# Expert products of a hybrid decoder: four equal column groups, 32x32 transpositions on VectorE, slabs of 1.75 MB

### What does this kernel compute?

```python
D_MODEL, SEQ, N_EXPERTS, TOP_K = 1024, 256, 8, 2
D_FF_EXPERT = 7 * D_MODEL // 2          # 3584

def swiglu(t, w_gu, w_down):
    gu = t @ w_gu
    gate, up = jnp.split(gu, 2, axis=-1)
    return (jax.nn.silu(gate) * up) @ w_down

def moe_swiglu(x, w_router, w_gu, w_down):
    ...
    top_v, top_i = lax.top_k(logits, TOP_K)
    top_w = jax.nn.softmax(top_v, axis=-1)
    gates = jnp.sum(jax.nn.one_hot(top_i, N_EXPERTS, dtype=jnp.float32) * top_w[..., None], axis=1)
    out = jnp.zeros_like(t)
    for e in range(N_EXPERTS):
        out = out + gates[:, e:e + 1].astype(t.dtype) * swiglu(t, w_gu[e], w_down[e])
    return out.reshape(B, L, D)
```

### What was edited?

All four column groups get equal work: group j streams 448 features of its own past the three token blocks, one block after another (in the down product 256 output features). The hidden features are worked on in two groups of 4 x 448, each as a gate phase and an up phase of four slabs. With that layout VectorE's transposition in 32x32 squares puts the hidden features in place, so TensorE's transposes, their PSUM banks and ScalarE's copies go. Gate and up now take three PSUM banks each, 0 to 2 and 3 to 5. The weights of the experts come in slabs of 128 rows x 3584 numbers (1.75 MB), 24 to an expert, in eight slots: four over the old ring, three in the arena and one over the rows of the gather. The output rows of an expert lie in four partition groups and are copied into one tile by ScalarE and VectorE, and its scatter comes in one piece after the second slab of the next expert.

```diff
+QUADS = 4
+PIECE = 448
+GROUPS = D_FFE // (QUADS * PIECE)
+KT = PIECE // 32
+OUT_PIECE = D // QUADS
+BIG = 2 * QUADS * PIECE
+PH = KC // 2
...
+BIG_SLOTS = 8
+IN_RING = [2, 3, 0, 1]
+IN_ARENA, IN_ROWS = 3, 1
...
+            for j in range(len(IN_RING)):
+                sp.wait_ge(slab_taken, max(BIG_FREE[j]) + 1)
+                load_big(j, j)
+            sp.wait_ge(slab_used, SL_MOE)
+            for j in range(len(IN_RING), BIG_SLOTS - IN_ROWS):
+                load_big(j, j)
+            sp.wait_ge(x_ps, JOBS)
+            for j in range(BIG_SLOTS - IN_ROWS, BIG_SLOTS):
+                load_big(j, j)
+            with sp.Fori(1, N_BIG // BIG_SLOTS) as i:
+                for j in range(BIG_SLOTS):
+                    sp.wait_ge(big_used, BIG_SLOTS * i + (j - BIG_SLOTS + 1))
+                    load_big(j, BIG_SLOTS * i + j)
...
+                def pieces(out, x, w, first, last):
+
+                    for b in range(BLOCKS):
+                        for j, piece in w:
+                            mm = pe.matmul(out(j, b), x(b), piece, start=first(b), stop=last, skip_group_check=True)
+                    return mm
...
+                        mm = pieces(lambda j, b: PS[quad(j), bank + b, 0:PIECE],
+                                    lambda b: x_all[:, k, CAP * e + BLK * b:CAP * e + BLK * (b + 1)],
+                                    [(j, w[:, PIECE * (QUADS * c + j):PIECE * (QUADS * c + j + 1)]) for j in range(QUADS)],
+                                    lambda b: k == 0, k == KC - 1)
...
-                    for i in range(BLOCKS):
-                        mm = pe.transpose(PS[:, 4 + g % 2, P * i:P * (i + 1)],
-                                          hid_rows[:, g % 2, P * i:P * (i + 1)], eye[:, :])
...
-                        for j in range(BLOCKS):
-                            pe.matmul(PS[BLK * j:BLK * (j + 1), b, c:c + n], k(j),
-                                      w[:, w_main + width * run[0]:w_main + width * run[0] + n],
-                                      start=first, stop=last, skip_group_check=True)
-                        for i in run:
-                            mm = side(i)
...
+                        mm = pieces(lambda j, b: PS[quad(j), 6 + b // 2, OUT_PIECE * (b % 2):OUT_PIECE * (b % 2 + 1)],
+                                    lambda b: hid_T[:, g, b, BLK * c:BLK * (c + 1)], parts,
+                                    lambda b: t == 0 and b % 2 == 0, t == GROUPS * KT - 1)
...
+                for g in range(GROUPS):
+                    dve.wait_ge(gated, GROUPS * q + (g + 1))
+                    tt(hid, hid, PS[:, 0:BLOCKS, 0:PIECE]).then_inc(gate_used, 1)
+                    dve.wait_ge(gate_used, GROUPS * q + (g + 1))
+                    dve.wait_ge(big_used, BIG_EXPERT * q + 2 * PH * (g + 1))
+                    tt(hid, hid, PS[:, 3:3 + BLOCKS, 0:PIECE]).then_inc(rows_set, 1)
+                    dve.wait_ge(rows_set, GROUPS * q + (g + 1))
+                    dve.transpose(hid_T[:, g, :, :].rearrange("p b c -> p (b c)"), hid.rearrange("p b c -> p (b c)"))\
+                       .then_inc(hidT_set, 1)
```

More of the change, by code:

```diff
@@ L47 @@
 SL_MOE = SL_O2 + 4
-SL_EXPERT = FTE + FTE * KC // TILES
-N_SLABS = SL_MOE + EXPERTS * SL_EXPERT
+N_SLABS = SL_MOE
 Q_TILES = [(0, 96, 96), (96, 96, 192), (192, 80, 224)]
@@ L140 @@
 GROUP = 512
-GROUPS = D_FFE // GROUP
-SL_GROUP = 4
+QUADS = 4
[5 more added lines that the diff above has]
+PH = KC // 2
+BIG_GU = 2 * GROUPS * PH
+BIG_EXPERT = BIG_GU + D_FFE * D // P // BIG
+N_BIG = EXPERTS * BIG_EXPERT
+BIG_SLOTS = 8
+IN_RING = [2, 3, 0, 1]
+IN_ARENA, IN_ROWS = 3, 1
 CAP = 96
@@ L163 @@
 SPARE = 2432
-SL_YN, SL_SCATTER, SL_ADDED = 1, (1, 3), (3, 5)
-SL_SLOTS, SL_PUT = 0, 1
+BIG_SLOTS_AT, BIG_PUT, BIG_SCATTER = 0, 1, 1
 BLK = 32
 BLOCKS = CAP // BLK
-MAIN = BLOCKS * P
-OUT_MAIN, OUT_SIDE = 768, 256
 MASKS = ["low2", "low2T", "upper_eq", "upper"] + [f"off{b}" for b in LEVELS] + ["eye64"]
@@ L311, in build @@
         x_all = sb("x_all", [P, KC, EXPERTS * CAP])
-        hid_T = sb("hid_T", [P, GROUPS * BLOCKS, P])
+        hid_T = sb("hid_T", [P, GROUPS, BLOCKS, PIECE])
         hn_hi = sb("hn_hi", [P, TT, D], F32R)
         hn_lo = sb("hn_lo", [P, TT, D], F32R)
-        WORK_AT = KC * EXPERTS * CAP + GROUPS * BLOCKS * P + 2 * TT * D
+        ROWS_AT = KC * EXPERTS * CAP + GROUPS * BLOCKS * PIECE
+        WORK_AT = ROWS_AT + 2 * TT * D
         experts = sb("experts", [P, ARENA - WORK_AT - 4 * TILES * P])
@@ L326, in next_of @@
             return carve(taken[0] - int(np.prod(shape)), *shape, memory=experts)
[L328 to L332, removed]
+        hid = next_of(BLOCKS, PIECE)
+        y_rows = next_of(D)
+        logits_T = y_rows[0:EXPERTS, 0:TOKENS]
         router = next_of(KC, EXPERTS)
@@ L347, in build @@
         tri = places[:, PASSES * CAP:PASSES * CAP + P]
+        BIG_AT = ARENA - IN_ARENA * BIG
+        assert WORK_AT + taken[0] <= BIG_AT and IN_ROWS * BIG <= 2 * TT * D
+        ring_flat = ring[:, :, :].rearrange("p s c -> p (s c)")
+        big = [ring_flat[:, BIG * i:BIG * (i + 1)] for i in IN_RING]
+        big += [carve(BIG_AT + BIG * i, BIG) for i in range(IN_ARENA)] + [carve(ROWS_AT + BIG * i, BIG) for i in range(IN_ROWS)]
+        BIG_FREE = [[n for n in range(SL_MOE - SLOTS, SL_MOE)
+                     if BIG * i < TILES * P * (n % SLOTS + 1) and TILES * P * (n % SLOTS) < BIG * (i + 1)]
+                    for i in IN_RING]
         sq_flat = sq_r[:, :, :].rearrange("p k t -> p (k t)")
@@ L366, in build @@
         rows_set, gate_used = sem("hidden_rows_set"), sem("gate_times_sigmoid")
-        hidT_ps, hidT_kept = sem("hidden_T_in_psum"), sem("hidden_T_kept")
+        hidT_set = sem("hidden_T_set")
+        big_loaded = [sem(f"expert_slab_loaded{j}") for j in range(BIG_SLOTS)]
+        big_used = sem("expert_slab_multiplied")
         hn_ps, hn_hi_set, hn_split = sem("tokens_T_in_psum"), sem("tokens_T_rounded"), sem("tokens_T_split")
@@ L408, in build @@
         yn_rounded, yn_split = sem("expert_out_rounded"), sem("expert_out_split")
-        y_moved = sem("side_features_of_out_moved")
+        y_moved_a, y_moved_v = sem("out_rows_moved_by_scalar"), sem("out_rows_moved_by_vector")
         slots_ps, slots_kept = sem("slot_gates_in_psum"), sem("slot_gates_kept")
@@ L413, in build, with moved @@
         s_out = sem("out_stored")
+        def moved(j, b):
+            return (y_rows[BLK * b:BLK * (b + 1), OUT_PIECE * j:OUT_PIECE * (j + 1)],
+                    PS[BLK * j:BLK * (j + 1), 6 + b // 2, OUT_PIECE * (b % 2):OUT_PIECE * (b % 2 + 1)])
         block = ctx.enter_context(nc.Block())
@@ L446, in more_slabs, with load_big @@
                     sp.dma_start(ring[:, n % SLOTS, :], A["slabs"][n, :, :]).then_inc(loaded[n % SLOTS], 16)
-            more_slabs(SLOTS, SL_MOE + SLOTS, slab_taken)
-            more_slabs(SL_MOE + SLOTS, N_SLABS, slab_used)
+            more_slabs(SLOTS, SL_MOE, slab_taken)
+            def load_big(j, n):
+                sp.dma_start(big[j].unsqueeze(1), A["moe"][bass.ds(n, 1), :, :].rearrange("s p c -> p s c"))\
+                  .then_inc(big_loaded[j], 16)
+            for j in range(len(IN_RING)):
[11 more added lines that the diff above has]
+                    load_big(j, BIG_SLOTS * i + j)
             sp.wait_ge(rt_dve, RT_FLAG)
@@ L453, in _ @@
                 with sp.Fori(0, PASSES - 1) as i:
[L454 to L460, removed]
+                    for j in range(BIG_SLOTS):
+                        sp.wait_ge(big_used, N_BIG * i + (N_BIG + j - BIG_SLOTS + 1))
+                        if j == BIG_SLOTS - IN_ROWS:
+                            sp.wait_ge(x_ps, JOBS * i + 2 * JOBS)
+                        load_big(j, j)
+                    with sp.Fori(1, N_BIG // BIG_SLOTS) as c:
+                        for j in range(BIG_SLOTS):
+                            sp.wait_ge(big_used, N_BIG * i + BIG_SLOTS * c + (N_BIG + j - BIG_SLOTS + 1))
+                            load_big(j, BIG_SLOTS * c + j)
             for k in range(0, KC, 2):
@@ L1123, in scatter @@
                 pe.wait_ge(yn_split, 2 * q + (part + 1))
[L1124 to L1128, removed]
+                bank = 4 + 2 * part
                 for m in range(4 * part, 4 * part + 4):
@@ L1142, in expert @@
             def expert(o, q, e):
[L1143 to L1147, removed]
-                        pe.wait_ge(zsum[3], 4 * q + 1)
-                    elif g == 0:
-                        pe.wait_ge(put_kept, 2 * o + 2)
-                    for i in range(BLOCKS):
-                        mm = pe.transpose(PS[:, 4 + g % 2, P * i:P * (i + 1)],
-                                          hid_rows[:, g % 2, P * i:P * (i + 1)], eye[:, :])
-                    mm.then_inc(hidT_ps, 1)
@@ L1156, in four @@
[L1156 to L1166, removed]
-                        for j in range(BLOCKS):
-                            pe.matmul(PS[BLK * j:BLK * (j + 1), b, c:c + n], k(j),
```

(155 more changed lines are left out.)

### Where does the old version spend its time?

How to read it: one execution, slowest core, us unless ns; L and a number is a source line. 1 busy time by engine, 2 the same in 40 slices (tenths; PEclk the granted TensorE clock), 3 DMA queues, 4 the chain that set the end, 5 groups by cost and what they waited for, 6 DMA issues and landing times.

```text
span 1627.3 us, 50132 instructions
## 1 busy us (share of the span) xinstructions
PE 1581.9 (97%) x22870; PEld 1425.3 (88%) x22870; DVE 500.0 (31%) x882; ACT 370.9 (23%) x731; POOL 125.7 (8%) x148
## 2 busy tenths in 40 slices
PE   8999999999999999999999999999999999999996
PEld 6779999969989978898997997997997988988985
DVE  3866555477934455300100100100100101101003
ACT  4756444346512233300000100100000000000002
POOL 3330000300033522000000000000000000000000
PEclk9999999999999999999999999999999999999998
DMA  9533445513300002399999999999999999999991
GB/s 261 206 130 122 166 177 210 214 53 117 149 3 4 4 29 87 141 374 376 385 384 386 373 380 383 362 384 400 366 372 405 368 380 386 365 378 391 368 386 61
DMA packets 60989, 426.70 MB, mean 262 GB/s; under 512 B 6999, under 2 KB 8135, under 8 KB 10104
## 3 DMA queue, kind: packets, MB, share of 16 engines
q1 hardware_dynamic: 58776, 416.52, 67.0%
q0 software_dynamic: 2016, 7.13, 1.7%
HBM read 422.28 MB, written 1.12 MB: 260 GB/s over the span
## 4 chain that ended last, share of the span: by engine, by line
PE 73%; DVE 2%; ACT 1%; issue 1%; POOL 0%; ACTq 0%; DVEq 0%
PE PS L1161 31%; PE PS L1168 23%; PE PS L911 6%; PE PS L582 5%; PE PS L1152 2%; PE PS L930 1%; PE PS L1081 1%; PE PS L1131 1%; PE PS L939 1%; DVE arena L1546 1%; PE PS L1132 1%; PE PS L637 0%; PE PS L902 0%; PE PS L1139 0%; PE PS L1028 0%
## 5 line engine op out<-in xcount | busy, mean ns | idle before, releaser
L1161 PE MATMUL PS<-ring,x_all 128*32 128x128 f32 x5376 | 600.2, 273 | 0.0
L1168 PE MATMUL PS<-ring,x_all 128*32 128x384 f32 x5376 | 592.2, 487 | 0.7 <-issue 0.7
L1161 PEld LDWEIGHTS PS<-ring,x_all 128*32 128x32 f32 x5376 | 581.6, 110 | 0.2
L1161 PE MATMUL PS<-ring,hid_T 128*32 128x256 f32 x1344 | 292.9, 379 | 0.0
L1168 PE MATMUL PS<-ring,hid_T 128*32 128x512 f32 (+1 forms) x2688 | 292.0, 486 | 0.0
L1168 PEld LDWEIGHTS PS<-ring,x_all 128*32 128x32 f32 x5376 | 213.9, 109 | 11.0 <-issue 8.2
L1546 DVE TENSOR_TENSOR experts<-experts,PS 128x384 f32<-128x384 f32 (+1 forms) x113 | 62.2, 550 | 481.6 <-ACT experts L1485 242.6
L1161 PEld LDWEIGHTS PS<-ring,hid_T 128*32 128x32 f32 x1344 | 147.2, 110 | 48.3
L1546 DVE TENSOR_TENSOR w_lo<-ring,w_hi 128x2048 fp32r<-128x2048 f32 x55 | 127.3, 2315 | 87.4 <-PE PS L582 53.4
L1485 ACT ACTIVATE experts<-PS 128x384 f32<-128x384 f32 x56 | 27.5, 491 | 527.8 <-PE PS L1161 527.8
L1247 ACT ACTIVATE w_hi<-ring 128x2048 fp32r<-128x2048 f32 x53 | 101.5, 1915 | 150.2 <-issue 83.9
(11 more groups left out here) (282 smaller groups left out, 1851.7 us busy)
## 6 DMA issues: line engine op xcount, KB each, us to landing
ring<-in_slabs SPq DMA_DIRECT2D x394, 1024.0 KB, 7.0
arena<-in_lora POOLq DMA_DIRECT2D x1, 1152.0 KB, 5.7
h<-in_h SPq DMA_DIRECT2D x2, 544.0 KB, 5.3
arena<-bias_lines POOLq DMA_DIRECT2D x1, 1056.0 KB, 20.2
arena<-bias_lines POOLq DMA_DIRECT2D x1, 1040.0 KB, 24.3
ring<-in_slabs SPq DMA_DIRECT2D x4, 256.0 KB, 8.1
arena<-in_lora POOLq DMA_DIRECT2D x1, 1024.0 KB, 12.3
out<-h SPq DMA_DIRECT2D x4, 256.0 KB, 2.2
```

Of the source, the lines that this page charges most:

```text
L1161: return pe.matmul(PS[BLK * BLOCKS:P, b, c:c + width], k(i), w[:, w_side:w_side + width], start=first and c == 0, stop=last, skip_group_ch ...
L1168: pe.matmul(PS[BLK * j:BLK * (j + 1), b, c:c + n], k(j), w[:, w_main + width * run[0]:w_main + width * run[0] + n], start=first, stop=last ...
```

### What were the times without the change?

| | |
|---|---|
| median of 3 runs | 1631.55 us (1630.25 to 1631.64) |
| the profiled execution | 1629.21 us, span 1627.3 us |
| TensorE matmul / weight load busy | 97% / 88% of the span |
| VectorE / ScalarE busy | 31% / 23% |
| moved by DMA | 426.70 MB, 262 GB/s over the span |
| granted TensorE clock, mean | 0.987 of full speed |

### What did the forecast say?

TensorE was taken as the expert stage's limit, transfers close behind. Savings of 34 us (transposes) and 9 us (even groups) made 43 us, or 1588 us; with some late waits and about 1 us of copies, 1591 us, range 1580 to 1606.

### What happened to the run time?

Change in run time: -2.5%.

The kernel after takes 1589.92 us (median of 4 runs, 1589.49 to 1593.54) against 1631.6 us of before (also of 4 runs), a ratio of 0.9745 with a 95% interval of 0.9721 to 0.9768: faster by 41.7 us.

The account below looks back on a forecast made before the run.

Parts of the forecast that it names:

- The step that read the 11.09 us of one group of hidden features: Expert stage: of 11.09 us per group, 0.61 are transposes and draining on TensorE; over 56 groups, 34 us saved.
- The step that gave 9 us to the even groups: Gate and up products: 192 instructions of 448 columns take 72.2 us per expert instead of 73.4, saving 9 us in all.
- The price of one more start: Fourth column group, gate and up products: each additional instruction costs 2.4 ns, two cost 5 ns.
- The sum of these two: Expert stage: moved transpositions and even column groups together save 43 us, giving 1588 us.
- the prediction's 110.5 us for an expert: Expert stage after the change: one expert takes 110.5 us, which needs 399 GB/s from the transfers.
- its rival's 943 us: Expert slabs: 14 KB rows at 360 GB/s or less take 943 us, about 1645 us total; chance of slower 0.05.
- the one on the transfers: Expert slab transfers: 380 / 0.98 = 388 GB/s at most; with 12.8 MB loaded early, 356 of 352 MB wanted.
- some late waits for slabs: Late in the expert stage: transfers are just enough, with some waits; no separate size given.
- free room for the early slabs: Before the experts: DMA stands at 0.00, so seven of eight slots (12.8 MB) can be filled then.
- The 1 us for the longer copies at the end: Last expert: its output copies cost about 1 us; earlier ones hide behind two slabs of the next expert.

### Why was the prediction right?

The forecast was 1591 us, the measured time 1589.92 us. The main cause is that TensorE, which sets the pace of the experts, no longer transposes the hidden rows: with that alone moved to VectorE, in the old tiling and with the old ring, the kernel took 1595.5 instead of 1630.8 us, and its experts 898.65 instead of 933.17 us. The even column groups give nearly all of the rest: 8.2 us lie between that kernel's experts and those of the change (890.45 us), and making the fourth group uneven again in the kernel after cost 7.7 us there.

- The step that read the 11.09 us of one group of hidden features as 10.48 us of weight tiles and 0.61 us of transposes with the draining around them, 34 us in all, was right. Without the transposes a group took 10.48 us and the experts 34.5 us less. VectorE's 1.58 us for a transposition of 128x1344 lie between idle times of 15 and 16 us and delay nobody.
- The step that gave 9 us to the even groups was right in kind and nearly in size. A round of 448 columns takes 0.3758 us (0.376 forecast). With the fourth group's instructions cut in three again, a round took 0.3832 us and the experts 7.7 us more. The price of one more start, forecast as 2.4 ns, came out as 3.7 ns from that round and as 2.5 ns from the 7.7 us of the whole stage; the gap between the two is unexplained. An expert gained 1.07 us rather than 1.2.
- The sum of these two, 43 us for the experts, was measured as 42.7.
- One small slip: the prediction's 110.5 us for an expert started from eight times 115.9 us, 927 us, and not from the 933.17 us that the experts took. With the measured 116.49 us an expert, the same saving gives 111.1, and 111.10 was measured. For the same reason its rival's 943 us is 10 us above the stage of before, not 16.
- The step that failed is the one on the transfers: dividing 380 GB/s by the busy share 0.98 gave 388 GB/s as the most to be had, and some late waits for slabs were put into the forecast. There were none: TensorE shows no wait for a slab in the experts. The change moves 398 GB/s at 0.99, and the unchanged ring with its 8 KB rows moved 393 to 400 GB/s when only the transposes had left TensorE. The same share of 0.98 stood beside 380 GB/s before and beside 399 GB/s in a stretch of the change. The rate was what TensorE's use of the slots asked for: the queue waited 739 us in all for TensorE to free them, and the trace of before showed the same, 674.7 us in 900. Ahead of the experts, where the early slabs did not wait for TensorE, 420 GB/s were moved between 640 and 650 us. Nor was the length of the rows needed: with half rows of 7 KB the experts took 890.44 us. So the rival, in which the 14 KB rows move at 360 GB/s or less and the time is 1645 us, was far off.
- The forecast of 1591 us added about 3 us to the sum's 1588, about 1 for copies at the end and the rest for waits late in the experts. That the time came out so near is luck in this last part: what was set aside for late waits was lost ahead of the experts instead, which start at 672.18 instead of 669.11 us. The forecast had counted the idle DMA engines before the experts as free room for the early slabs. But the four small loads of the router (the product that chooses the experts) are issued at the same time; three slabs of 1.75 MB went beside them, the last small load landed after 10.1 instead of 2.4 us, and TensorE waited 2.8 us for it (1.0 us for ScalarE before). With the early slabs held until these loads were down, the last landed in 2.7 us and the router started 7.63 us after the norm ahead of it, as before the change, instead of 9.46; in the time of that kernel, 1589.67 us, the gain doesn't show. That is 1.8 of the 3.07 us. The other 1.2 us are the gather's (the products that collect each expert's tokens): 14.06 us against 12.86. Its granted clock was 0.55 between 657.4 and 664.0 us, the lower of the two levels (1.2 GHz) for most of it; it fell in a stretch (652.0 to 657.4 us) in which TensorE was busy 2.97 of 5.40 us. Before the change it was 0.76 between 656 and 662 us. With the fourth group uneven again TensorE waited as long for the small load (2.9 us), and yet the gather took 12.84 us. So this part doesn't follow from the wait, and it was not shown to belong to the change.
- The 1 us for the longer copies at the end was right for the copies alone: from the first of them to the scatter (the products that put the outputs back in their places) are 3.91 instead of 2.70 us. The end as a whole stayed the same (25.07 and 25.02 us), because the scatter took 7.27 instead of 8.53 us in a stretch with a higher granted clock (0.89 between 1560 and 1570 us, before 0.72 between 1600 and 1610).

The Trainium skill, page "DMA: Bandwidth & Descriptors", section "Queues, rings and completion order", says that a DMA engine takes turns between its queues packet by packet, draining a whole packet of one before it switches. The landing times of the small load go the same way, if a packet is what the profile counts as one, here a row: 10.1 us beside rows of 14 KB, 7.4 us beside rows of 7 KB in transfers of half the size, 2.7 us with no slab beside it.

### What carries over to other kernels?

Price a change on the engine that sets the pace by the distance between starts of equal work: the difference between a group's period and the sum of its tiles told the cost of the transposes to 1 us in 34, although the engine's busy share was 97% before and after. Don't take the rate divided by the DMA share for the rate that can be had while the queue is waiting for free slots; ask who waits for whom. And when a prefetch is moved into idle time, look for the small loads that are needed in that same time, and hold the prefetch until they have landed. Here that took TensorE's 2.8 us of waiting for the small load out of the trace, though the time did not show it.

### What did the runs show of the hardware?

- The DMA share is no linear gauge: 380 GB/s stood at 0.98 (rows of 8 KB), 394 to 401 GB/s at 0.98 to 0.99 (rows of 14 KB), and 393 to 400 GB/s at 0.99 to 1.00 (rows of 8 KB again, with the transposes off TensorE). These rates are TensorE's pace. The most seen in a stretch of 10 us with slabs queued and not waiting for TensorE was 420 GB/s at 1.01 (430 GB/s with the early slabs held, between 650 and 660 us); whether it can be kept up longer is not shown.
- A small transfer beside large ones landed late: 64 KB in 2.4 to 2.7 us alone, 7.4 us beside slabs in 7 KB rows (two transfers a slab), 10.1 us beside slabs in 14 KB rows.
- The four column groups of TensorE run side by side with weights of their own, at 0.3758 us per round of 448 float32 columns (two rounds a product); the weight loads' busy share fell from 88% to 64% of the span while the same products were done in less time.
- VectorE transposes 128x1344 float32 in 32x32 squares in 1.58 us and 128x384 in 0.58 us.
